# Order of the bias and weight matmuls of a gated spatial mix: phase by phase, or half by half

**Trace summary.** The page is one execution under the profiler, slowest core; times in us unless marked ns, Lnnn a source line. Parts: engine busy times, 40 slices in busy tenths (PEclk is TensorE's granted clock), DMA queues, the critical chain, the costliest instruction groups (busy, mean ns, idle before and its releaser), DMA issues.

```text
span 2256.0 us, 36554 instructions
## 1 busy us (share of the span) xinstructions
PE 2164.4 (96%) x13988; PEld 1947.4 (86%) x13988; DVE 1492.0 (66%) x2165; ACT 1007.3 (45%) x1495; POOL 370.1 (16%) x262
## 2 busy tenths in 40 slices
PE   5899999999999999999999999999999999999998
PEld 4899999999999999998777777888888787888997
DVE  6565888676657879978977444698433365756554
ACT  2443556645444565544244443432132244655453
POOL 0230302310501212203201012120020120011120
PEclk8999999999999999999999999999999999999999
DMA  7766566575665746672544322266532244644552
GB/s 264 277 208 214 201 228 225 187 260 180 205 224 180 267 156 212 203 263 92 187 140 137 112 70 84 92 203 205 198 104 97 80 150 137 218 150 150 187 187 94
DMA packets 111704, 396.52 MB, mean 176 GB/s; under 512 B 12216, under 2 KB 15936, under 8 KB 111424
## 3 DMA queue, kind: packets, MB, share of 16 engines
q1 hardware_dynamic: 110272, 390.18, 51.2%
q0 software_dynamic: 1280, 4.20, 0.6%
HBM read 393.28 MB, written 1.05 MB: 175 GB/s over the span
## 4 chain that ended last, share of the span: by engine, by line
PE 84%; DVE 9%; ACT 2%; issue 2%; DMA 1%; SPq 0%; POOL 0%; DVEq 0%; ACTq 0%; POOLq 0%
PE bank L453 22%; PE bank L455 22%; PE bank L454 22%; DVE w_lo L1269 4%; DVE stage L1290 2%; PE bank L506 2%; PE bank L774 2%; PE bank L507 2%; PE bank L508 1%; PE bank L813 1%; PE bank L538 1%; PE bank L616 1%; ACT w_hi L881 1%; DMA stage<-in_stream 1%; DVE rstd L1287 1%
## 5 line engine op out<-in xcount | busy, mean ns | idle before, releaser
L1269 DVE TENSOR_TENSOR w_lo<-stage,w_hi 128x1024 fp32r<-128x1024 f32 x536 | 692.5, 1300 | 583.7 <-ACT w_hi L881 581.1
L881 ACT ACTIVATE w_hi<-stage 128x1024 fp32r<-128x1024 f32 x536 | 567.0, 1060 | 940.6 <-PE bank L455 712.9
L453 PE MATMUL bank<-h_hi,w_hi 128*128 128x256 f32 (+1 forms) x2720 | 838.9, 308 | 17.0 <-DVE w_lo L1269 9.1
L454 PE MATMUL bank<-h_lo,w_hi 128*128 128x256 f32 (+1 forms) x2720 | 833.2, 306 | 0.0
L455 PE MATMUL bank<-h_hi,w_lo 128*128 128x256 f32 (+1 forms) x2720 | 833.1, 306 | 0.0
L453 PEld LDWEIGHTS bank<-h_hi,w_hi 128*128 128x128 f32 x2720 | 521.4, 192 | 44.9 <-DVE w_lo L1269 11.7
L454 PEld LDWEIGHTS bank<-h_lo,w_hi 128*128 128x128 f32 x2720 | 521.5, 192 | 23.4 <-issue 0.7
L455 PEld LDWEIGHTS bank<-h_hi,w_lo 128*128 128x128 f32 x2720 | 521.2, 192 | 22.6
L1290 DVE SCALAR_TENSOR_TENSOR stage<-stage,cvec 128x1024 f32<-128x1024 f32 x192 | 265.5, 1386 | 15.6 <-ACT cvec L974 13.1
L453 PE MATMUL bank<-f_hi,w_hi 128*128 128x512 f32 (+1 forms) x512 | 173.5, 339 | 0.0
L454 PE MATMUL bank<-f_lo,w_hi 128*128 128x512 f32 (+1 forms) x512 | 173.1, 338 | 0.0
(11 more groups left out here) (217 smaller groups left out, 2963.6 us busy)
## 6 DMA issues: line engine op xcount, KB each, us to landing
stage<-in_stream SPq DMA_DIRECT2D x728, 512.0 KB, 4.2
bias<-in_bias POOLq DMA_DIRECT2D x16, 256.0 KB, 3.4
X<-in_x SPq DMA_DIRECT2D x2, 1024.0 KB, 10.3
cvec<-in_cvec SPq DMA_DIRECT2D x3, 512.0 KB, 6.1
decay<-in_decay SPq DMA_DIRECT2D x1, 1024.0 KB, 7.5
out<-X SPq DMA_DIRECT2D x1, 1024.0 KB, 4.8
rope<-in_rope SPq DMA_DIRECT2D x2, 256.0 KB, 5.5
dfts<-in_dfts SPq DMA_DIRECT2D x1, 512.0 KB, 8.5
```

The source lines that it names most:

```text
L453: mm(out, w_hi[:, slot, w], xh[:, c, 0:T], start=first, stop=False)
L454: mm(out, w_hi[:, slot, w], xl[:, c, 0:T], start=False, stop=False)
L881: A(w_hi[:, m % NR, :], stage[:, n % NS, :], ACT.Copy).then_inc(hi_ready, 1)
L1269: do(V.tensor_tensor(w_lo[:, m % NR, :], stage[:, n % NS, :], w_hi[:, m % NR, :].bitcast(F32), ALU.subtract), unit_done, n + 1)
```

**Starting point.**

- median of 3 runs: 2252.84 us (2250.86 to 2257.82)
- the profiled execution's own time: 2257.82 us
- its span in the trace: 2256.0 us
- TensorE matmul busy: 2164.4 us (96%)
- TensorE weight load busy: 1947.4 us (86%)
- VectorE busy: 1492.0 us (66%)
- ScalarE busy: 1007.3 us (45%)
- GpSimd busy: 370.1 us (16%)
- chain that ended last, by engine: TensorE 84%, VectorE 9%, ScalarE 2%, issue 2%, DMA 1%

**Reference program.**

```python
SGU_CHUNK, SGU_HEADS, SGU_HEAD_DIM = 128, 4, 64

def sgu_mix(u, v, sgu_w, sgu_b):
    ...
    vn = ((v32 - mu) * lax.rsqrt(var + EPS)).astype(v.dtype)
    vc = vn.reshape(B, n_chunks, SGU_CHUNK, SGU_HEADS, SGU_HEAD_DIM)
    mixed = jnp.einsum('hpq,bcqhd->bcphd', sgu_w, vc) + sgu_b.T[None, None, :, :, None]
    return u * mixed.reshape(B, L, SGU_WIDTH)

def second_block(...):
    for l in range(DEPTH):
        ...
        attn = neighbourhood_attention(apply_rope(to_heads(q), cos, sin), apply_rope(to_heads(k), cos, sin), ...)
        mix = merge_branches(pool_mix(...), sgu_mix(u, vs, sgu_w[l], sgu_b[l]), attn.reshape(...), ...)
        ...
```

**Modification.** Before, a chunk did the two mixing matmuls of both heads first and then the two bias matmuls, so that the two halves of the partitions took turns. After, each head does its mixing matmul and at once its bias matmul; then comes the other head. The matmuls, their operands, the waits and the signals are the same in number and kind. The argument `skip_group_check` is dropped; it is an option of the build.

```diff
                         for tk in range(T // P):
                             wait_taken(pe, grp(L, "vs", tk))
-                            o = [out[64 * e:64 * e + 64, tk * P:(tk + 1) * P] for e in range(2)]
                             for e in range(2):
                                 hd = 2 * fc + e
-                                mm(o[e], vn[:, tk, hd * 64:(hd + 1) * 64], wsgu[:, hd, :], start=True, stop=False,
-                                   skip_group_check=True)
-                            for e in range(2):
-                                hd = 2 * fc + e
-                                last = mm(o[e], ones[32 * hd:32 * hd + 1, 0:64], sgub[32 * hd:32 * hd + 1, :],
-                                          start=False, stop=True, skip_group_check=True)
+                                o = out[64 * e:64 * e + 64, tk * P:(tk + 1) * P]
+                                mm(o, vn[:, tk, hd * 64:(hd + 1) * 64], wsgu[:, hd, :], start=True, stop=False)
+                                last = mm(o, ones[32 * hd:32 * hd + 1, 0:64], sgub[32 * hd:32 * hd + 1, :],
+                                          start=False, stop=True)
                         close_group(last, g)
```

**Effect.** New time over old: 1.0051, so slower.

The kernel became slower: 2266.01 us (2262.65 to 2266.58, 6 runs) against 2254.74 us (2247.5 to 2257.82, 6 runs) before. The ratio is 1.0051 with a 95% interval of 1.0033 to 1.0068, that is 7.4 to 15.3 us. The profiled execution after took 2265.0 us and spans 2263.2 us, 7.2 us more than the one before. The busy totals do not say where the time went: TensorE 2175.8 us (2164.4 before), VectorE 1491.0 us (1492.0), with 13988 matmul records in both. The places have to be looked at.

The account below looks back on a forecast made before the run. The prediction took TensorE to bound the kernel as a whole, but the first scores to wait for VectorE where the change acts. Extra mix time fitting the room summed to 0, giving 2253 us, range 2248 to 2259.

Parts of the forecast that it names:

- the scores of the first attention head wait for VectorE's rotated k2: Behind the mix, TensorE idles until VectorE ends the rotated k2: 3.37 us in layer 2, 1.27 us in layer 3.
- the overlap between neighbours is small: In the mix, four records last 0.44 us but follow at 0.365 us, so neighbours overlap only a little.
- The price of losing the overlap: In the mix, a chunk costs 0.87 us instead of 0.73: 1.1 us in layer 2, 0.56 us in layer 3.
- the 3.37 and 1.27 us of room: TensorE's idle time between mix and first scores in layers 2 and 3, claimed to hold the mix's extra time.
- the sum on the path: Net effect over layers 2 and 3: 0, whether chunks lengthen into the room or shorten and the wait grows.
- The way to a slower kernel that the prediction named: In the mix, records wait 0.318 us each on their half: 2.54 us a chunk, 2270 us in all; slower: chance 0.04.
- only the length of the mix counts: In layers 2 and 3, no matmul is added or removed; only changed chunk time against the room matters, sum 0.

**Why the prediction was wrong.**

The main cause: the change doubled how often TensorE goes from a matmul with 128 rows of weights to one with a single row and back. Each matmul between two such changes of kind takes a step of 0.36 us at full clock, and the matmuls of two heads share a step only if they are of one kind. Before, the two heads' mixing matmuls shared one step and their bias matmuls the next, 0.73 us for a chunk; after, every matmul has its own, 1.44 us for a chunk. With the change's order kept and the bias row replaced by an operand of 128 rows, which leaves the bias out, the kernel took 0.9997 (0.9983 to 1.0011) of the time before, and a chunk 0.44 us; the first scores came 9.75 us (layer 2) and 4.27 us (layer 3) behind the start of the mix, against 9.72 and 4.27 us before the change and 16.14 and 6.79 us after it. The Trainium skill (TensorEngine Tiling (Array Packing), Key Properties) states: "Changing tiling mode (not just tile) drains the TensorE"; the traces agree, if 128 rows and one row are taken as two modes, with 0.36 us where the rows of weights change, and 0.22 us for a further matmul of the same kind on the same half.

Point by point:

- That in the kernel before the scores of the first attention head wait for VectorE's rotated k2, with 3.37 us of idle TensorE time in layer 2 and 1.27 us in layer 3, was right. In every kernel whose mix ended early enough (the kernel before; the one with 128 rows; the one with runs of one kind, in layer 2) the scores start 0.10 us behind VectorE.
- That the overlap between neighbours is small was wrong, and this is the step that failed. The prediction read four records lasting 0.44 us and following at 0.365 us as four that nearly queue up. They were two pairs side by side: in the trace before, the two heads' records start 0.006 to 0.007 us apart. The price of losing the overlap was set at 0.14 us a chunk; it is 1.44 - 0.73 = 0.71 us at full clock. So the extra time did not fit in the 3.37 and 1.27 us of room, and the sum on the path was not 0. The prediction counted how often neighbours change the half, which the change halves, and not how often they change kind, which it doubles. The pairs could be read from the trace before; the step of a matmul without its partner could not, as none of the mix runs alone there.
- The clock was left out. The granted clock falls from 1.00 to 0.50, the lower of its two levels (1.2 GHz), about 5 us into the mix in layer 2, before and after the change alike. Before, that stretch held only the last chunk and the idle wait, and cost nothing. After, the rest of the mix ran there at 0.62 us a step. At 0.36 us the 32 steps of layer 2 (eight chunks of four) would take 11.5 us, and they took 16.14 us; the 16 steps of layer 3 would take 5.8 us, and took 6.79 us. So of the 8.9 us that the two mixes lost in the traces (6.4 us in layer 2, 2.5 us in layer 3), about 4.6 + 1.0 = 5.6 us are the lower clock, and 3.3 us are steps at full clock beyond the room.
- The way to a slower kernel that the prediction named, that each record waits for the one before it on its half, at 2.54 us a chunk, was not the mechanism. Its size came from the length of a record, not from a step, and added up the records of both halves, though the wait was on one. Matmuls of one kind on one half followed each other at 0.22 us, in runs of one head's matmuls and, with 128 rows in both, also where each adds to the result of the one before. And matmuls of different kinds took 0.36 us even when they were on different halves and added to different places: with one head's mixing matmuls and the other head's bias matmuls taking turns, the kernel took 1.0029 (1.0015 to 1.0042) of the time before.
- That only the length of the mix counts was right. The kernel before with its mix done twice, which has as many steps as the kernel after, took 1.0041 (1.0026 to 1.0056) of the time before; the change took 1.0051 (1.0033 to 1.0068).

The two mixes lost 8.9 us in the traces, the spans of the two traces differ by 7.2 us, and the runs put the loss at 11.3 us between medians, with an interval of 7.4 to 15.3 us. The difference is not resolved. Why the clock falls in some of these orders and not in others is not shown either.

**What to carry to other kernels.**

When small matmuls use part of the array, group them by the shape of their weights: neighbours of one kind on different halves run side by side, and each change between 128 rows and one row starts a new step. A one-row bias matmul in between is not a small one here: a second matmul with as many rows as its neighbours, in the same order, shortened the chunk from 1.44 to 0.44 us. That kernel left the bias out; a bias row filled up with rows of zeros, which would keep it, was not run. And room behind a stage is to be counted at the clock that is granted in that room, since a stage that grows into it may run at the lower level.

**What the runs showed of the hardware.**

- With all matmuls of one kind, the two halves ran as two streams: in the order after the change, but with 128 rows in the second matmul too, the second head's first matmul started 0.013 us behind the first head's first record, ahead of the first head's second matmul, which stands before it in the program. Four matmuls of two records each took 0.44 us, half of the 4 x 0.22 us that one half alone needs.
- The granted clock fell to 0.50 while the records of TensorE covered the whole window, where matmuls of the two kinds took turns, also with both heads side by side in the kernel that does the mix twice. It stayed at 1.00 for the 8.2 us of a mix in runs of one kind. In layer 3 of the kernel with 128 rows in every matmul, the four records of the first scores took 1.95 us at a granted clock of 1.00, where they took 3.75 us at 0.50 in the kernel before.
